# C tables turned inside the query slab on their own loads, later norm weights behind the keys, and the router on four column groups with unused products between its steps

## What was changed

TensorE transposes C into PD between the two token tiles of slab q, once C's four loads have landed; the loads of B are asked for only after those of C. The transpose of the later norm weights moves from before slab k to after it (into PD), with the wait for their load. One 128x512 product whose result is unused is added before the first slab. ScalarE copies the tables in the new order.

In the router each product has the weights (32 columns) as the stationary operand and the tokens moving, into one of four column groups (partitions 0, 32, 64, 96) by k modulo 4. The four partial sums are copied to SBUF by ScalarE and added by a product with a stacked identity. VectorE instead of ScalarE copies the second tile's last transposes. Three products whose result is unused (`keep_busy`) stand between the steps, and the two residual products of tile 0 are moved earlier.

```diff
 @block.gpsimd
             pool.wait_ge(s_slot[2], 16)
+            pool.wait_ge(s_bc, 64)
             for c, n in enumerate(("ssm_b_re", "ssm_b_im")):
...
 @block.tensor
             turn_raw(0, PC)
+            warm_up(1)
             first_slab()
-            natural("q", PB, hnR, ("rope", 1))
+            def turn_c():
+                pe.wait_ge(s_bc, 64)
+                take(PD, ("cta", 1))
+                for c in range(2):
+                    for j in range(4):
+                        last = turn(pt[PD][:, (4 * c + j) * P:(4 * c + j + 1) * P], craw[:, c, j, :])
+                last.then_inc(S["tabp"], 1)
+            natural("q", PB, hnR, ("rope", 1), between=turn_c)
...
-            pe.wait_ge(s_tables, 48)
-            turn(pt[PC][:, 640:640 + 2 * KD], graw_later).then_inc(S["tabp"], 1)
-            pe.wait_ge(s_bc, 128)
-            take(PD, ("cta", 1))
-            for c in range(2):
-                for j in range(4):
-                    last = turn(pt[PD][:, (4 * c + j) * P:(4 * c + j + 1) * P], craw[:, c, j, :])
             last.then_inc(S["tabp"], 1)
             natural("k", PA, hnR, ("rope", 2))
...
             pe.wait_ge(s_tables, 48)
             for t in range(NT):
-                last = pe.matmul(pt[PD][:, P * t:P * (t + 1)], ones, diag[:, t], start=True, stop=True)
-            last.then_inc(S["tabp"], 1)
+                pe.matmul(pt[PD][:, P * t:P * (t + 1)], ones, diag[:, t], start=True, stop=True)
+            turn(pt[PD][:, 512:512 + 2 * KD], graw_later).then_inc(S["tabp"], 1)
             natural("v", PB, hnR, ("vev", 1))
...
             def route(t, ks, first, done):
                 for k in ks:
-                    last = pe.matmul(pt[PB][:, 512 * t:512 * t + NE], (h0T, h1T)[t][:, k, :], wr[:, k, :],
-                                     start=(k == ks[0] and first), stop=(k == ks[-1] and done))
+                    g = NE * (k % 4)
+                    last = pe.matmul(pt[PB][g:g + NE, 512 * t:512 * t + P], wr[:, k, :], (h0T, h1T)[t][:, k, :],
+                                     start=first, stop=done)
...
+            def sum_logits(t):
+                pe.wait_ge(S["acopy"], 5 + t)
+                pe.matmul(pt[PB][:, 512 * t + 256:512 * t + 256 + NE], partial_logits[:, t], con[:, C_M32:C_M32 + NE],
+                          start=True, stop=True).then_inc(S["lgp"], 1)
+            def keep_busy():
+                pe.matmul(pt[PC][:, 0:512], ident, h3[:, 0, 0:512], start=True, stop=True)
...
-            route(0, range(KD), True, True)
+            route(0, range(4), True, False)
+            route(0, range(4, 8), False, True)
+            pe.wait_ge(S["hta"], 2)
+            route(1, range(4, 8), True, False)
+            take(PA)
+            add_residual(0, 0, True)
             pe.wait_ge(S["comb"], COMB_XO + 11)
             turn_second(V, range(4))
-            pe.wait_ge(S["hta"], 2)
-            route(1, range(4, 8), True, False)
-            pe.wait_ge(S["acopy"], 5)
+            sum_logits(0)
+            keep_busy()
+            pe.wait_ge(S["hta"], 3)
             route(1, range(4), False, True)
+            add_residual(0, 1, True)
+            sum_logits(1)
+            keep_busy()
             pe.wait_ge(S["msk"], 1)
             pe.matmul(ranks[:, 0:NE], up, msk[:, 0, :], start=True, stop=True)
             pe.matmul(ranks[:, NE:2 * NE], ones, msk[:, 0, :], start=True, stop=False)
-            take(PA)
-            add_residual(0, 0, True)
+            keep_busy()
             pe.wait_ge(S["msk"], 2)
             pe.matmul(ranks[:, NE:2 * NE], up, msk[:, 1, :], start=False, stop=True).then_inc(S["rkp"], 1)
...
             last.then_inc(S["rkp"], 1)
-            add_residual(0, 1, True)
+            keep_busy()
...
 @block.scalar
-            act.wait_ge(S["htp"], 3)
-            copy(h1T[:, 0:4], bank(PA, 1).rearrange("p (k l) -> p k l", k=4)).then_inc(S["acopy"], 1)
+                act.wait_ge(S["lgp"], 2 * t + 1)
+                copy(partial_logits[:, t], pt[PB][:, 512 * t:512 * t + P]).then_inc(S["acopy"], 1)
...
 @block.vector
+            dve.wait_ge(S["htp"], 3)
+            dve.tensor_copy(h1T[:, 0:4], V.rearrange("p (k l) -> p k l", k=4)).then_inc(S["hta"], 1)
```

More of the change, by code:

```diff
@@ L364, in build @@
         nmax = part(960, NT)
+        partial_logits = part(64, NT * P).rearrange("p (t l) -> p t l", t=NT)
         gT = lam8[0:NE, 0:L]
@@ L455, in _ @@
             load_chunk(sp, 0, 4, 4)
-            sp.wait_ge(S["lgp"], NT)
+            sp.wait_ge(S["lgp"], 3)
             sp.wait_ge(S["root"], 7)
@@ L614, in weights, with natural @@
                 return got
-            def natural(slab, u, xT, *who, tokens=None):
+            def natural(slab, u, xT, *who, tokens=None, between=None):
                 ws = weights(slab)
@@ L629, in natural @@
                             last.then_inc(s_used, 1)
+                    if t == 0 and between:
+                        between()
             def turn_raw(t, u):
@@ L705, in flipped_product, with warm_up @@
                 last.then_inc(S["prod"], 1)
+            def warm_up(n):
+                for _ in range(n):
+                    pe.matmul(pt[PB][:, 0:512], big[:, 0:P], big[:, 0:512], start=True, stop=True)
             pe.wait_ge(S["epsv"], 1)
-            for _ in range(WARM_UP):
-                pe.matmul(pt[PB][:, 0:512], big[:, 0:P], big[:, 0:512], start=True, stop=True)
+            warm_up(WARM_UP)
             pe.wait_ge(s_con, 32)
@@ L726, in _ @@
             for c in range(2):
-                turn(pt[PC][:, 512 + c * G:512 + (c + 1) * G], prep[:, 4096 + c * P:4096 + (c + 1) * P])
-            pe.wait_ge(s_tables, 48)
-            turn(pt[PC][:, 640:640 + 2 * KD], graw_later).then_inc(S["tabp"], 1)
-            pe.wait_ge(s_bc, 128)
-            take(PD, ("cta", 1))
-            for c in range(2):
-                for j in range(4):
-                    last = turn(pt[PD][:, (4 * c + j) * P:(4 * c + j + 1) * P], craw[:, c, j, :])
+                last = turn(pt[PC][:, 512 + c * G:512 + (c + 1) * G], prep[:, 4096 + c * P:4096 + (c + 1) * P])
             last.then_inc(S["tabp"], 1)
@@ L752, in _ @@
             pe.wait_ge(S["tokv"], 2)
+            pe.wait_ge(S["gains"], 3)
             flipped("ga0", PA, hnT, ("gates", 1))
@@ L1170, in _ @@
             for j in range(2):
-                pe.wait_ge((S["acopy"], m_xn)[j], (6, 1)[j])
+                pe.wait_ge((S["acopy"], m_xn)[j], (7, 1)[j])
                 for c in range(2):
@@ L1276, in block_of @@
                 if early == GAIN_AT:
-                    pe.wait_ge(S["acopy"], 7)
+                    pe.wait_ge(S["acopy"], 8)
             def last_blocks():
@@ L1412, in _ @@
             act.wait_ge(S["tabp"], 1)
[L1413 to L1416, removed]
             copy(ct_[:, 0:512], pt[PD][:, 0:512])
             act.activation(ct_[:, 512:1024], pt[PD][:, 512:1024], ACT.Copy, scale=-1.0).then_inc(S["cta"], 1)
+            act.wait_ge(S["tabp"], 2)
+            copy(wi_[:, 0:512], pt[PC][:, 0:512])
+            copy(lam8[:, 0:2 * G], pt[PC][:, 512:512 + 2 * G]).then_inc(S["taba"], 1)
             act.wait_ge(s_u4, 8 * 16)
             copy(u5, u4.rearrange("p t (a h) -> p a t h", a=8)).then_inc(S["u4r"], 1)
+            act.wait_ge(S["tabp"], 3)
+            copy(gains[:, KD:3 * KD], pt[PD][:, 512:512 + 2 * KD]).then_inc(S["gains"], 1)
             slab_done(act, "v")
@@ L1433, in _ @@
             slab_done(act, "ga0")
-            act.wait_ge(S["tabp"], 1)
+            act.wait_ge(S["tabp"], 2)
             copy(a1[:, 0:1024], unit(PA)).then_inc(S["gates"], 1)
@@ L1866, in lag0 @@
                 dve.wait_ge(S["kse"], 1)
-            dve.wait_ge(S["tabp"], 1)
+            dve.wait_ge(S["tabp"], 2)
             for t in range(WAY_IN_SPLIT - 3):
@@ L1891, in _ @@
             weigh_factors(3)
+            dve.wait_ge(S["gains"], 3)
             gained(1, 0, PC, memT)
@@ L2138, in _ @@
             combined(h1a, h1a, X, behind=COMB_XO + 10)
+            dve.wait_ge(S["htp"], 3)
+            dve.tensor_copy(h1T[:, 0:4], V.rearrange("p (k l) -> p k l", k=4)).then_inc(S["hta"], 1)
             def top(t):
-                dve.wait_ge(S["lgp"], t + 1)
-                link(dve.scalar_tensor_tensor(lg[:, t], pt[PB][:, 512 * t:512 * t + NE], r3[:, t:t + 1], brt, ALU.mult, ALU.add))
+                dve.wait_ge(S["lgp"], 2 * t + 2)
+                link(dve.scalar_tensor_tensor(lg[:, t], pt[PB][:, 512 * t + 256:512 * t + 256 + NE], r3[:, t:t + 1], brt, ALU.mult, ALU.add))
                 link(dve.max(top8[:, t], lg[:, t]))
@@ L2287, in _ @@
                         block_of(NE + j)
-            dve.wait_ge(S["acopy"], 7)
+            dve.wait_ge(S["acopy"], 8)
             for t in range(NT):
```

## The program it belongs to

```python
def s5_direction(u, a_re, a_im, log_dt, b_re, b_im, c_re, c_im, reverse):
    ...                                    # b_re, b_im, c_re, c_im are small tables per group
    return (jnp.einsum('lbgp,ghp->lbgh', xr, c_re) - jnp.einsum('lbgp,ghp->lbgh', xi, c_im))

def moe_ffn(hn, w_router, b_router, w_e1, b_e1, w_e2, b_e2):
    t = hn.reshape(-1, d)                                  # 256 tokens x 1024
    logits = jnp.dot(t, w_router) + b_router               # 32 experts
    top_v, top_i = lax.top_k(logits, TOP_K)                # 4 of 32
    gates = jax.nn.softmax(top_v, axis=-1)
    ...                                                    # each expert: [.,1024]x[1024,2048], SwiGLU, x[1024,1024]

def reference(...):
    h = x
    h = h + hybrid_mixer(rms_norm(h, norm_mix_g), ...)     # q, k, v, u, g_a, g_s = hn @ w_in
    h = h + cross_attention(rms_norm(h, norm_cross_g), rms_norm(mem, norm_mem_g), ...)
    h = h + moe_ffn(rms_norm(h, norm_ffn_g), ...)
    return rms_norm(h, norm_final_g)
```

## Baseline

| | |
|---|---|
| median of 3 runs | 1279.78 us (1278.18 to 1281.03) |
| the profiled execution's own time | 1276.53 us |
| its span | 1274.5 us |
| TensorE busy | 1240.2 us, 97% |
| VectorE busy | 414.0 us, 32% |
| ScalarE busy | 171.3 us, 13% |
| HBM read | 453.07 MB, 357 GB/s over the span |
| mean granted TensorE clock | 0.996 |

### Its profile

How to read it: one execution, slowest core, us unless ns; L and a number is a source line. 1 busy time by engine, 2 the same in 40 slices (tenths; PEclk the granted TensorE clock), 3 DMA queues, 4 the chain that set the end, 5 groups by cost and what they waited for, 6 DMA issues and landing times.

```text
span 1274.5 us, 15144 instructions
## 1 busy us (share of the span) xinstructions
PE 1240.2 (97%) x6112; PEld 560.3 (44%) x6112; DVE 414.0 (32%) x853; ACT 171.3 (13%) x302; POOL 113.0 (9%) x107
## 2 busy tenths in 40 slices
PE   9999999999999999999999999999999999999997
PEld 4488886759543333333333333333333333333332
DVE  6899785476442111111221111121111112111111
ACT  2043333011220000000100000000000000000002
POOL 4699300010000000000000000000000000000000
PEclk9999999999999999999999999999999999999999
DMA  9543476582899999999999999999999999999996
GB/s 260 171 166 132 104 151 233 202 306 80 344 357 428 428 427 426 428 428 427 427 428 427 428 427 428 428 428 429 428 426 427 428 427 429 428 428 429 428 427 258
DMA packets 56053, 455.97 MB, mean 358 GB/s; under 512 B 4905, under 2 KB 7153, under 8 KB 31041
## 3 DMA queue, kind: packets, MB, share of 16 engines
q1 hardware_dynamic: 53024, 450.73, 86.1%
q0 software_dynamic: 1664, 3.90, 2.3%
q10 hardware_dynamic: 1312, 0.59, 0.3%
HBM read 453.07 MB, written 1.61 MB: 357 GB/s over the span
## 4 chain that ended last, share of the span: by engine, by line
PE 80%; DMA 15%; ACT 2%; SPq 1%; DVE 1%; issue 1%; DVEq 0%; ACTq 0%
PE pt L1209 27%; PE pt L1232 16%; PE pt L666 10%; DMA ring<-in_w_e 10%; PE pt L693 6%; PE pt L1134 4%; PE pt L603 4%; PE pt L1118 4%; DMA low<-in_w_e 3%; PE pt L627 2%; PE pt L703 2%; PE pt L1199 2%; DMA ring<-in_norm_cross_g 2%; ACT wi_ L1379 1%; SPq L389 1%
## 5 line engine op out<-in xcount | busy, mean ns | idle before, releaser
L1209 PE MATMUL pt<-ring,uT_ 128*64 128x512 f32 x1192 | 266.3, 595 | 3.7 <-DMA ring<-in_w_e 3.7
L1209 PEld LDWEIGHTS pt<-ring,uT_ 128*64 128x64 f32 x1192 | 83.2, 137 | 178.8 <-issue 170.4
L2165 DVE COPY ct_<-ct_ 128x2 f32 x31 | 5.3, 170 | 451.9 <-PE pt L1209 429.3
L1232 PE MATMUL pt<-ring,wi_ 128*64 128x512 f32 x560 | 124.5, 596 | 3.7 <-ACT wi_ L1379 3.7
L1209 PE MATMUL pt<-stage,uT_ 128*64 128x512 f32 x400 | 91.4, 604 | 5.1 <-issue 3.7
L1209 PE MATMUL pt<-low,uT_ 128*64 128x512 f32 x384 | 86.3, 595 | 1.5 <-DMA low<-in_w_e 1.5
L666 PE MATMUL pt<-spare,stage 128*128 128x256 f32 x384 | 84.2, 380 | 0.0
L1570 ACT ACTIVATE wi_<-pt 128x512 f32<-128x512 f32 x32 | 19.1, 597 | 452.3 <-PE pt L1209 452.3
L2249 DVE TENSOR_SCALAR wi_<-pt 128x512 f32<-128x512 f32 x32 | 22.1, 692 | 177.2 <-PE pt L1209 177.2
L666 PEld LDWEIGHTS pt<-spare,stage 128*128 128x128 f32 x384 | 72.6, 190 | 10.5 <-issue 0.7
L1232 PEld LDWEIGHTS pt<-ring,wi_ 128*64 128x64 f32 x560 | 38.9, 137 | 77.0 <-issue 72.0
(11 more groups left out here) (369 smaller groups left out, 1297.4 us busy)
## 6 DMA issues: line engine op xcount, KB each, us to landing
ring<-in_w_e SPq DMA_DIRECT2D x112, 2048.0 KB, 25.6
low<-in_w_e SPq DMA_DIRECT2D x38, 2048.0 KB, 24.7
stage<-in_w_e SPq DMA_DIRECT2D x36, 2048.0 KB, 26.5
stage<-in_w_in SPq DMA_DIRECT2D x13, 1024.0 KB, 9.8
stage<-in_w_xkv SPq DMA_DIRECT2D x8, 1024.0 KB, 5.8
ring<-in_w_mix_out SPq DMA_DIRECT2D x4, 1024.0 KB, 9.9
stage<-in_w_xq SPq DMA_DIRECT2D x4, 1024.0 KB, 16.9
ring<-in_w_xo SPq DMA_DIRECT2D x4, 1024.0 KB, 7.4
```

The costliest lines, as they stand in the source:

```text
L1209: last = pe.matmul(pt[u][SLOTS * g:SLOTS * (g + 1), 512 * b:512 * (b + 1)], x[:, k % 4, k // 4], w, start=(k == 0), stop=(k == KD - 1))
L1232: last = pe.matmul(pt[u][SLOTS * h:SLOTS * (h + 1), at:at + 512], hidden[:, c, g], ring_slot[n][:, D * c + 512 * h:D * c + 512 * (h + 1)], ...
```

## Forecast, written ahead of the run

TensorE was taken to bound 40 to 366 us and transfers at 428 GB/s the expert stage. 1279.8 - 1.6 (front) - 0.5 (router) = 1277.7 us, range 1275.4 to 1280.0.

## Timing with the edit

Change in run time: -0.3%.

| | before | after |
|---|---|---|
| median | 1279.03 us (1276.28 to 1283.53, 10 runs) | 1275.49 us (1274.23 to 1277.41, 10 runs) |
| ratio after/before, 95% interval | | 0.997 (0.9956 to 0.9983) |
| the profiled execution's own time | 1276.53 us | 1275.46 us |
| its span | 1274.5 us | 1273.6 us |
| its mean granted TensorE clock | 0.996 | 0.997 |

The change made the kernel 3.5 us faster by the medians, while the two profiled executions differ by 1.07 us.

The account below looks back on a forecast made before the run.

Parts of the forecast that it names:

- Front: a stall of 1.6 us goes, nothing more: Before slab k: TensorE's 1.6 us standstill on the later norm weights goes, the work staying the same; 1.6 us saved.
- VectorE still waits for the same load, but has slack: In the front: VectorE still waits for the later norm weights' load, but slack behind it absorbs this; no cost counted.
- The extra product before the first slab costs nothing: Before the first slab: the added product with unused result falls into a gap of TensorE and costs nothing.
- Router: 0.5 us from the full clock: Router's end: at 2.4 GHz the gather starts 0.9 us earlier, runs about 0.2 shorter; handoffs and fillers return about 0.6.
- The feared way to the other side, later logits of tile 1: Router: ScalarE copy and queued residual and filler products delay tile 1's logits 2.5 us, eating the front's gain: 1280.7 us.
- Time saved ahead of the expert stream counts in full: Before the expert stage: its length is fixed by transfers, and the stream's dip at 369 to 372 us exceeds the saving.

## Afterwards

### Why the prediction missed the size: the stall costs its length and then a slower clock

**The main cause.** TensorE stalled about 1.6 us on the load of the later norm weights, and in some executions its clock then fell from 2.4 to 1.2 GHz, which made slab k, the product behind the stall, about 1.7 us longer. The front part of the change (C transposed earlier, the norm weights later, B's loads held back) removes both, and this is why the whole change took 1275.49 us against 1279.03. With the front part alone the kernel took 1276.36 us against 1279.90 (ratio 0.9967, 0.9952 to 0.9983), as much as with the whole change (0.997); with the router part alone it took 1279.83 (1.0002, 0.9989 to 1.0015). With the stall left in place and merely filled by two unused products it took 1276.99 against 1279.71 (0.9975, 0.9958 to 0.9993). How often the clock falls at this stall was not traced: of two traces with the stall of 1.5 to 1.6 us left unfilled one shows it.

**Front: a stall of 1.6 us goes, nothing more.** This step failed: the term was mis-sized, at 1.6 us where the front part alone gained 3.5 by the medians. It put what the clock loses behind the stall at nothing, as the one trace at hand showed no fall there. In the traces of the kernel before and the whole change it is 1.35 us at slab v's end, but the profiled execution of the kernel before was one in which the clock held behind the stall (1.00 from 36 to 56 us, 0.996 on the mean of the whole kernel). Only 13 of the 58 executions of that kernel timed beside the experiments reached 0.996; their mean is 0.9943, and over them the time rises by about 1.0 us for each 0.001 of clock lost (correlation -0.82). The ten executions after have a mean of 0.9971, and their times spread by a standard deviation of 0.9 us against 2.5. An estimate from these numbers: 0.0028 of clock is 2.8 us, and with 1.35 us of stall makes 4.1, beside 4.3 us between the means (1279.89 and 1275.62). At an equal clock little more than the stall is left: among executions of 0.996 or more, the kernel before took 1277.5 us on the mean (5 of 35) and the front part alone 1275.8 (9 of 12), 1.7 us apart. The fall itself was traced in the kernel with only the router changed, where the first quarter of slab k took 5.30 us behind the same stall instead of 3.60. Which executions of the kernel before had their fall there, which in the router and which elsewhere (the same trace has a second fall at 211 us, behind another gap), no trace says; the split rests on the filled stall and on these figures. The Trainium skill's page "TensorE: Matmul & The Clock Gate", section "What's actually happening", says of the rise of the clock at a kernel's start that the number of products before it varies between runs of the same kernel. The traces here show such a difference for a fall: the same instructions followed the same stall at 1.00 in one execution and at 0.50 in another.

**VectorE still waits for the same load, but has slack.** This failed as well. With only the norm weights moved behind slab k, VectorE did wait, and its slack was not enough: TensorE stalled 1.5 us at 67.5 us instead, and the kernel took 1277.85 us against 1279.71 (0.9989, 0.9971 to 1.0006). In the change VectorE did not wait at all, since holding the loads of B behind those of C brought the landing of the norm weights' group of loads from 39.6 to 34.2 us or earlier. I had read the added wait on GpSimd's queue as a detail of order. Alone, with C's place unchanged, it made the kernel slower (1281.95 us against 1279.90, 1.0015, 1.0001 to 1.0030), because C's transposes still waited for B. Neither piece alone gave a gain clear of noise; the whole front part did. With the norm weights alone moved, VectorE's slack also shrank by GpSimd's earlier start: in the rotation of the queries and keys the two operations with both inputs in SBUF took 0.43 and 0.42 us with GpSimd idle (the kernel before), and 1.39 and 1.28 beside it, while those reading PSUM stayed at 0.69. The Trainium skill's page "SBUF — State Buffer", section "Who interferes with whom", says that a VectorE instruction with two SBUF inputs contends with a GpSimd instruction that reads SBUF; the trace agrees with these numbers.

**The extra product before the first slab costs nothing.** This held to 0.04 us: the first slab's product starts at 8.28 us instead of 8.24, and slab q at 22.97 instead of 22.93. The product was not tested by itself.

**Router: 0.5 us from the full clock.** The step failed, and the traces name the piece. The stretch from VectorE's last residual addition to the first expert product did not shrink by 0.5 us but grew by 0.2 (11.20 to 11.42), and the gather, which was to run 0.2 us shorter, took 1.95 us in both. I let a filler at full clock replace a residual product at half clock ahead of the gather. The clock did stay full (1.00 at 360 us, before 0.50), but tile 1's logits reach VectorE 4.96 us after its last residual addition (353.71 to 358.67) instead of 4.02 (354.65 to 358.67), behind a ScalarE copy and a residual product, and the last filler again holds the gather. The same stretch in all eight traces:

| kernel | router | clock there | us |
|---|---|---|---|
| loads of B held; norm weights moved | old | full | 9.86; 9.85 |
| before | old | at half 359.1 to 362.5 us | 11.20 |
| stall filled | old | 0.77 over 354 to 369 us | 12.83 |
| front part alone | old | at half 356.6 to 366.8 us | 14.35 |
| whole change; router part alone | new | full | 11.42; 11.42 |
| whole change, no unused products | new | 0.89 over 354 to 369 us | 11.51 |

The new router is 1.6 us slower than the old one at its best and 2.9 us faster than the old one at its worst. On the mean it is worth nothing that shows. It may buy a smaller spread: the standard deviation is 0.9 us for the whole change and 1.5 us for the front part alone, but with 10 and 12 executions that difference is not clear of chance. Nor do the unused products show a gain: the whole change without them took 1275.78 us (0.9973, 0.9962 to 0.9985). The feared way to the other side, later logits of tile 1, was real in kind, but 0.94 us instead of 2.5.

**Time saved ahead of the expert stream counts in full.** This held. In all eight traces the execution's time less the start of the first expert product lies between 910.3 and 911.1 us (before 1276.53 - 365.85 = 910.7; after 1275.46 - 365.13 = 910.3; front part alone 1278.10 - 367.51 = 910.6), though that start varies from 364.4 to 369.7 us.

### What to carry to other kernels

A short stall of TensorE is priced by its length plus what the clock may lose behind it, and a single trace may show the one without the other: look at the granted clock of every timed execution before taking the traced one as typical. Where a stall can't be removed, an unused product in it is a cheap test of that price. With a load that lands late, ask which loads of other queues are in flight beside it, and who else waits for the same group: here holding back GpSimd's loads of B let loads issued by SyncE land at least 5 us earlier.

### What the runs showed of the hardware

- A stall of 1.53 us was followed by a stretch at 1.2 GHz of about 3.4 us in one execution, and the same stall of 1.56 us by none in another. At a later place a gap of 1.86 us was followed by a fall at 211 us, and gaps of 1.20 and 1.54 us there, in the kernels before and after, by none.
- The clock also fell with TensorE never idle: in the old router it went to half at 359.1 us after about 4.5 us of transposes and 32-column products, in an execution of the front part alone at 356.6 us, and it stayed down 3.4 us in the one and 10.2 us in the other.
- Products into four 32-column groups run side by side: 24 products of 128 columns took 0.86 us and 8 of them 0.43, so 27 ns for each further one, though each one's record lasts about 0.27 us. Of the 128-column transposes, which use the whole width, 4 took 0.63 us and 8 took 1.04, about 100 ns for each further one.
- A VectorE operation on two SBUF inputs of 128x256 took 0.42 us with GpSimd idle and 1.28 to 1.39 us beside a GpSimd operation; one with an input in PSUM kept its 0.69 us.
